# Three small steps of the gates and key norms moved to later places among the projection blocks

### What does this kernel compute?

```python
h = rmsnorm(x, ln1)
qa, ka, va, fa, qkv_b, z, bb, aa = split_cols(h @ w_in)
lf = log_sigmoid(fa + b_f)                    # forget gates of the attention heads
beta = sigmoid(bb)
g = -exp(a_log) * softplus(aa + dt_bias)      # decay gates of the DeltaNet heads
...
c = silu(short_conv(conv_in, w_conv))         # causal, 4 taps
k = kb * rsqrt(sum(kb * kb, -1) + L2_EPS)     # per head: the key sums
gc = cumsum(g)                                # within a chunk
qg = q * exp(gc)
kg = k * exp(gc[..., -1:] - gc)               # needs the last row of each chunk
```

### What was edited?

Three entries of AUX change their place. The order of all steps stays as it was, and so does what each computes. The gate transposes move from behind group (2,2) to behind (3,0), the key sums of head 0 from (3,1) to (3,2), and the spread of the last rows from (3,2) to (4,0). The key sums of head 1 stay at (4,1).

```diff
 AUX = {
-    (2, 2): ("gates", 0), (3, 1): ("ksum", 0), (3, 2): ("spread", 0), (4, 1): ("ksum", 1), (4, 2): ("kn", 0),
+    (3, 0): ("gates", 0), (3, 2): ("ksum", 0), (4, 0): ("spread", 0), (4, 1): ("ksum", 1), (4, 2): ("kn", 0),
```

### What does the profiler show before the change?

One profiled execution on the slowest core, in us unless ns is written; L12 is line 12 of the kernel. 1 busy time (PEld: TensorE's weight loads), 2 busy tenths in 40 slices (PEclk: granted clock), 3 DMA queues, 4 the chain that ended last, 5 costly groups with the idle time before them and its releaser, 6 DMA issues.

```text
span 585.0 us, 8688 instructions; the slowest of 8 cores (569.6 to 585.0 us)
## 1 busy us (share of the span) xinstructions
PE 504.6 (86%) x3674; PEld 479.5 (82%) x3674; DVE 225.9 (39%) x432; ACT 189.0 (32%) x276; POOL 133.5 (23%) x104
## 2 busy tenths in 40 slices
PE   0145988798989989999999996998889999999995
PEld 0025987788888989797979886997889999999995
DVE  0499298544546952625541020155333200000002
ACT  2474423677624356431313021222132210000003
POOL 3062421111150003611111035825590000000000
PEclk9996999799999999999999997599799999999998
DMA  4920211021231973511007019625599999996000
GB/s 136 217 87 0 73 37 36 2 70 50 70 100 57 321 244 104 140 37 37 2 0 180 2 39 276 210 73 176 158 260 302 350 323 325 348 321 244 2 1 36
DMA packets 59758, 79.67 MB, mean 136 GB/s; under 512 B 15788, under 2 KB 44608, under 8 KB 59720
## 3 DMA queue, kind: packets, MB, share of 16 engines
q1 hardware_dynamic: 51368, 71.50, 39.7%
q0 software_dynamic: 1536, 4.21, 2.3%
q10 hardware_dynamic: 6816, 3.41, 1.9%
HBM read 70.15 MB, written 8.97 MB: 135 GB/s over the span
## 4 chain that ended last, share of the span: by engine, by line
PE 63%; DVE 17%; ACT 8%; DMA 5%; issue 5%; another core or an unknown queue 3%; SPq 0%; DVEq 0%; ACTq 0%
PE PS L1630 10%; PE PS L1635 10%; PE PS L1469 6%; PE PS L1474 6%; PE PS L1470 6%; DVE acc L1033 4%; DMA x_all<-xT 4%; DVE x_all L967 3%; PE PS L1567 2%; PE PS L1528 2%; PE PS L1552 2%; PE PS L1368 1%; DVE acc L1032 1%; PE PS L1367 1%
## 5 line engine op out<-in xcount | busy, mean ns | idle before, releaser
L1469 PE MATMUL PS<-act_hi,hi_a 128*128 128x342 f32 x384 | 125.6, 331 | 1.2 <-ACT hi_a L708 1.2
L1470 PE MATMUL PS<-act_lo,hi_a 128*128 128x342 f32 x384 | 121.7, 321 | 0.0
L396 POOL TENSOR_TENSOR lo_a<-raw_a,hi_a 128x1024 fp32r<-128x1024 f32 x16 | 42.4, 2647 | 211.7 <-ACT hi_a L708 211.7
L1469 PEld LDWEIGHTS PS<-act_hi,hi_a 128*128 128x128 f32 x384 | 73.1, 190 | 2.4 <-issue 2.3
L1470 PEld LDWEIGHTS PS<-act_lo,hi_a 128*128 128x128 f32 x384 | 73.2, 191 | 1.0 <-issue 1.0
L1474 PE MATMUL PS<-act_hi,lo_a 128*128 128x342 f32 x384 | 68.1, 319 | 0.0
L1474 PEld LDWEIGHTS PS<-act_hi,lo_a 128*128 128x128 f32 x384 | 61.7, 188 | 0.0
L1630 PE MATMUL PS<-a_t,raw_c 128*128 128x130 f32 x512 | 59.1, 275 | 0.0
L1635 PE MATMUL PS<-u_t,raw_c 128*128 128x130 f32 x512 | 58.8, 275 | 0.0
L1630 PEld LDWEIGHTS PS<-a_t,raw_c 128*128 128x128 f32 x512 | 58.2, 191 | 0.0
L1635 PEld LDWEIGHTS PS<-u_t,raw_c 128*128 128x128 f32 x512 | 58.0, 191 | 0.0
(11 more groups left out here) (291 smaller groups left out, 831.5 us busy)
## 6 DMA issues: line engine op xcount, KB each, us to landing
raw_c<-wup SPq DMA_DIRECT2D x32, 512.0 KB, 16.7
raw_c<-wdn SPq DMA_DIRECT2D x32, 512.0 KB, 16.6
raw_a<-win SPq DMA_DIRECT2D x23, 512.0 KB, 4.8
x_all<-xT SPq DMA_DIRECT2D x3, 1368.0 KB, 21.1
wo_t<-wo SPq DMA_DIRECT2D x8, 512.0 KB, 9.6
spare_a<-win SPq DMA_DIRECT2D x6, 512.0 KB, 6.8
kn_d<-nat SPq DMA_DIRECT2D x4, 512.0 KB
kn_g<-kn_d SPq DMA_DIRECT2D x8, 256.0 KB, 5.3
```

The costliest lines, as they stand in the source:

```text
L396: eng.tensor_tensor(lo, raw, hi.bitcast(F32), ALU.subtract).then_inc(w_lo_done, 1)
L1469: pe.matmul(out, hi[:, k, 0:m], act_hi[:, k, cs], start=(k == 0), stop=False)
L1470: pe.matmul(out, hi[:, k, 0:m], act_lo[:, k, cs], start=False, stop=False)
```

### How fast was the old version?

| What | Value |
|---|---|
| Median time | 595.16 us |
| Profiled execution, its own time | 586.78 us |
| Its span, slowest core (569.6 to 585.0 over all) | 585.0 us |
| TensorE matmul busy | 504.6 us (86%) |
| VectorE busy | 225.9 us (39%) |
| ScalarE busy | 189.0 us (32%) |
| Last eight matmuls of groups (3,0), (3,1), (3,2) start | 89.60, 93.37, 98.86 us |
| Key sums of head 0 and head 1 start on TensorE | 94.63, 116.33 us |
| ScalarE squares key tiles 0, 1 and 2, start | 92.71, 102.82, 119.73 us |

### What was expected?

It took VectorE and ScalarE, handing each other key tiles while TensorE waits, to set the pace there. Terms: -1.7 + 1.7 us on TensorE, +6 on the chain, so about +6 us or 1%: 600 us, from 590 to 609.

### Did it help?

Run time went up by 2.3%.

The change makes the kernel slower. The median is 611.85 us over four runs (600.30 to 629.62), against 591.81 us for the kernel before (587.09 to 642.51). The ratio is 1.0228, with a 95% interval of 1.0146 to 1.031: about 9 to 18 us more. So the loss is clear of zero, and whether it is over or under 2% isn't decided. Both medians hold runs in which one or both dies (four cores each) ran at a lower clock; the ratio leaves those out, and of the changed kernel it rests on 600.30 and 602.05 us.

What follows compares the result with a forecast made beforehand.

Steps and rivals of the forecast that it cites:

- The old waits would go and come back elsewhere: TensorE around the first key sums: 1.7 us saved at the gate transposes, then 6.2 us idle from 96.7 us.
- way to the other side: Second key sums: if they find the spread taken early, only the saved 1.7 us remains and the time is 593 us.
- The slip through the key tiles: VectorE and ScalarE chain over the key tiles: ScalarE's next square, before at 119.7 us, slips by 6 us.
- The forecast chain: ScalarE's logarithm ends near 108.6 us, not 106.3; second key sums start near 123.7, not 116.3, and end about 125.6.
- The mis-sized term: TensorE's granted clock: longer idle time may lower it, for another 1 us.
- The new table load: ScalarE, behind the third convolution's SiLU: a table load that the spread didn't need before, 1.3 us.
- The slip would be carried to the end: Later key tiles: the chain stays with VectorE and ScalarE, so nothing absorbs the 6 us.

### Why was the prediction right in direction and too small in size?

**What the slowdown is.** The change moved the gate transposes, the first key sums and the spread (`gates`, `ksum`, `spread`) by one or two groups. The main cause of the loss is the place that the gates and the spread thereby take on VectorE and ScalarE. With the three steps in their new places on TensorE, but VectorE and ScalarE handling the gates and the spread ahead of the convolution and the SiLU as before, the kernel ran at 0.999 of the time before (0.9959 to 1.0021). The change as made ran at 1.0228 (1.0146 to 1.031). Each step that VectorE took behind a convolution held a PSUM bank that the next key sums needed, and these held the tile that ScalarE wanted to square. So the stretch of the four key tiles, from ScalarE's first square of a key tile to the end of the fourth, grew from 43.8 to 52.8 us.

**The old waits would go and come back elsewhere: right.** The prediction said that TensorE's wait of 1.7 us ahead of the gate transposes would vanish and its wait of 6.1 us ahead of the spread would reappear ahead of the first key sums as 6.2 us. It did, at 6.2 us. VectorE's copies of the gates, now behind the second convolution, ended at 102.9 us, as forecast. The prediction's way to the other side, that the second key sums find the spread taken early, did not come about: ahead of them TensorE waited 9.5 us for the spread to be taken.

**The slip through the key tiles: right mechanism, too small.** The forecast was 6 us, and it was 9.0. Moving the gates alone gave 3.9 us, where the forecast had 2 us from them, and moving the spread alone 4.7 us. The forecast chain put the end of ScalarE's logarithm of the first key sums near 108.6 us, the start of the second key sums near 123.7 and their end at 125.6. They came at 110.6, 124.9 and 128.7 us.

**The mis-sized term is the clock.** The prediction named 1 us for a lower clock, left it out of its sum of 6 us, and let the key sums take the 1.9 us that they took before. But the key sums are the first work after the idle stretch, and two other engines wait for them. They ran at a granted clock of 0.50 to 0.52, the level of 1.2 GHz, and took 3.7 and 3.8 us. With TensorE kept at work during both waits they ran at 1.00 and took 1.98 us, and the slip was 5.5 us instead of 9.0. So the clock's share is 3.5 us, and what is left is close to the forecast 6 us. The Trainium skill, "TensorE: Matmul & The Clock Gate", Part 1, puts it as "the default state is throttled, and activity releases the throttle"; the filled waits agree with that at both key sums.

**The new table load: right.** The prediction charged a table load of 1.3 us to the spread's new place behind the SiLU. It is there and took 1.28 us. The Trainium skill, "ScalarE: Activation LUTs", section "What ACT_TABLE_LOAD costs", states about 1283 ns for the load, and the trace agrees. The drain of about 1380 ns that the section adds to it doesn't show here, and the measurement decides: the SiLU ended at 122.64 us, the load began at 122.66, and the first exponential at 123.95.

**The slip would be carried to the end: right, as far as the runs can tell.** Adding 10.85 us of idle multiplies on VectorE ahead of the third convolution, with no step moved, lengthened the key stretch by 9.4 us and the kernel by a ratio of 1.0192 (1.0128 to 1.0257), which is 7.5 to 15.1 us. In its profile 11.2 us were left of it at the end, so nothing later is seen to absorb it.

**The forecast time.** It was 600 us, in a range of 590 to 609, or 1% more. The two runs of the changed kernel that count took 600.30 and 602.05 us. That they lie so close to 600 is luck: the forecast started from 595.16 us, the median of three runs, while the kernel before ran in 587.09 and 588.46 us in others, so a base that was too high made up for a loss that was put too low. By the ratio the change cost 2.3%, over twice the forecast. The chances put 0.84 on a change within 2% and 0.13 on slower by more; as the interval of 1.0146 to 1.031 lies on both sides of 2%, the runs don't decide between the two.

**What lies beyond the slip stays open.** From the first key square to the end the changed kernel's profile is 11.4 us longer than that of the kernel before, and a second profile of the same changed kernel 8.6 us, with a slip of 9.0 us in both. The rest of the projection has 2.6 us more in the one and 1.1 in the other, the recurrence behind it 1.2 and 0.7. Among the kernels with only the key stretch altered, these two stages varied by up to 3 and 4 us. So the 9.0 us are the part that is explained; the interval of the ratio, about 9 to 18 us, just reaches them.

### What carries over to other kernels?

When several engines walk one list of steps, a step moved by one place for one engine passes other work on the others, so ask for every engine what stands ahead of the step in its new place. Here VectorE and ScalarE had to finish a whole convolution and a SiLU first. An idle wait of an engine is no gain to be had while a chain on other engines sets the pace: with those engines' order kept, TensorE's 1.7 us came back as a wait at the next step and the time stood at 0.999. And work that comes right after an idle stretch of TensorE as long as those here, 6.1 to 9.5 us, should be priced at the lower clock, all the more when other engines wait for it: the key sums took 3.7 and 3.8 us instead of 1.9.

### What did the runs show that wasn't expected?

- Filling a wait with unused matmuls shortened the changed kernel's key stretch by 3.5 us. From the first key square to the end its profile took 494.6 us, against 498.5 and 495.7 in two profiles of the change. The ratios to the kernel before, 1.016 (1.0043 to 1.0278) and 1.0228 (1.0146 to 1.031), overlap, so a gain in the whole time isn't shown. Whether it would help the kernel before wasn't tried; there the first step after the 6.1 us wait was the spread's, at a granted clock of 0.50.
- VectorE's copy of a 128x4 tile took 2.34 us in the changed kernel and 0.16 to 0.17 us before. It began at 114.20 us, 0.22 us after GpSimd had begun to subtract a weight tile (113.98 us, 2.53 us long), and both ended within 0.03 us of each other. In the kernel before, a two-column operation that began 0.17 us after such a subtraction took 2.23 us instead of 0.22, and it too ended with it, to 0.01 us. Not every VectorE operation beside such a subtraction was held: with VectorE and ScalarE in their old order, three small operations that read PSUM and a 128x1 copy ran beside one in their usual 0.15 to 0.18 us. Which operations are held wasn't tested.
